# One-hot gate products of a decoder block: the gate split into two rounded parts ahead of the transposes

**Profiler page.** How to read it: one execution, slowest core, us unless ns; L and a number is a source line. 1 busy time by engine, 2 the same in 40 slices (tenths; PEclk the granted TensorE clock), 3 DMA queues, 4 the chain that set the end, 5 groups by cost and what they waited for, 6 DMA issues and landing times.

```text
span 2316.1 us, 35790 instructions
## 1 busy us (share of the span) xinstructions
PE 2232.6 (96%) x14109; PEld 1947.4 (84%) x14109; DVE 1679.5 (73%) x3265; ACT 912.4 (39%) x1592; POOL 714.9 (31%) x646
## 2 busy tenths in 40 slices
PE   6899998999999999999999999999999999999998
PEld 2687787888887789889999999888888888888887
DVE  4387775554456854269998998788878888888887
ACT  2234675223123425255555554333333333333332
POOL 0356773000000000036774334433333333333320
PEclk9999998999999999999999999999999999999999
DMA  8233441111113232244445668998989898999893
GB/s 292 89 103 110 119 128 46 29 29 33 51 47 109 91 127 74 91 132 130 134 140 163 204 214 297 362 323 317 320 314 313 320 326 316 319 342 324 317 322 122
DMA packets 224998, 442.36 MB, mean 191 GB/s; under 512 B 22423, under 2 KB 138304, under 8 KB 224576
## 3 DMA queue, kind: packets, MB, share of 16 engines
q1 hardware_dynamic: 177040, 270.19, 35.3%
q0 software_dynamic: 45568, 163.60, 19.8%
q10 hardware_dynamic: 2224, 6.29, 0.7%
HBM read 394.16 MB, written 45.88 MB: 190 GB/s over the span
## 4 chain that ended last, share of the span: by engine, by line
PE 47%; DVE 8%; ACT 1%; issue 0%; DMA 0%; POOL 0%; ACTq 0%; DVEq 0%; POOLq 0%
PE bank L2092 23%; DVE hot_j L2330 5%; PE bank L1990 5%; PE bank L2078 4%; PE bank L2076 4%; PE bank L2077 4%; PE bank L1996 2%; PE bank L1960 2%; DVE hot_i L2325 2%; PE bank L1970 2%; PE bank L2012 1%; PE bank L2060 1%; DMA vg<-in_peer_v_dram,gidx 0%; DVE o_nat L2394 0%; DVE o_nat L2393 0%
## 5 line engine op out<-in xcount | busy, mean ns | idle before, releaser
L1922 POOL TENSOR_TENSOR ua_lo<-ua,ua_hi 128x512 fp32r<-128x512 f32 x128 | 193.9, 1534 | 384.5 <-ACT ua L2127 384.2
L2092 PE MATMUL bank<-vt_hi,wg_hi 128*128 128x512 f32 x768 | 248.0, 404 | 5.0 <-DVE wg_lo L2384 4.9
L1915 POOL DMA_INDIRECT ug<-in_peer_u_dram,gidx x128 | 145.3, 1135 | 328.6 <-DVE ug L2340 325.6
L2092 PE MATMUL bank<-vt_lo,wg_hi 128*128 128x512 f32 x768 | 238.6, 392 | 0.0
L2092 PE MATMUL bank<-vt_hi,wg_lo 128*128 128x512 f32 x768 | 238.2, 391 | 0.0
L2366 DVE TENSOR_TENSOR vt_lo<-vt_raw,vt_hi 128x1024 fp32r<-128x1024 f32 x128 | 156.3, 1221 | 92.1 <-ACT vt_hi L2214 92.1
L1944 POOL DMA_INDIRECT vg<-in_peer_v_dram,gidx x128 | 131.0, 1023 | 238.1 <-DVE g_acc L2355 226.1
L1990 PE MATMUL bank<-h_hi,ua_hi 128*128 128x384 f32 x512 | 177.5, 347 | 1.9 <-ACT ha L2140 1.9
L2076 PE MATMUL bank<-h_hi,uT_hi 128*128 128x384 f32 x512 | 176.8, 345 | 0.0
L2225 ACT ACTIVATE wg_hi<-wt 128x384 fp32r<-128x384 f32 x128 | 67.3, 526 | 276.6 <-DVE wt L2379 276.6
L2214 ACT ACTIVATE vt_hi<-vt_raw 128x1024 fp32r<-128x1024 f32 x128 | 135.3, 1057 | 98.4 <-PE bank L2092 98.4
(11 more groups left out here) (451 smaller groups left out, 5506.5 us busy)
## 6 DMA issues: line engine op xcount, KB each, us to landing
u_raw<-in_peer_u_dram SPq DMA_DIRECT2D x128, 512.0 KB, 6.6
vt_raw<-in_peer_v_dram SPq DMA_DIRECT2D x128, 512.0 KB, 6.2
gates<-g_stage SPq DMA_DIRECT2D x12, 2048.0 KB, 8.4
gate<-gates SPq DMA_DIRECT2D x32, 768.0 KB, 8.1
pj_raw<-in_w_in_dram SPq DMA_DIRECT2D x16, 1024.0 KB, 5.5
ada_w<-in_w_ada_dram POOLq DMA_DIRECT2D x32, 512.0 KB, 4.7
hid_keep<-ha POOLq DMA_DIRECT2D x64, 192.0 KB, 4.3
hl<-hid_keep SPq DMA_DIRECT2D x64, 192.0 KB, 8.2
```

Source lines behind the costliest of these rows:

```text
L1915: nc.gpsimd.indirect_dma_start(ug[s % RING][:], None, u_rows, bass.IndirectOffsetOnAxis(m.gidx[:, s:s + 1].bitcast(U32), 0)).then_inc(s_ug ...
L1922: nc.gpsimd.tensor_tensor(ua_lo[b % 2][:, 4 * q:4 * q + 4, :], ua[b % 2][:, 4 * q:4 * q + 4, :], ua_hi[b % 2][:, 4 * q:4 * q + 4, :].bitca ...
L2092: ins = pe.matmul(y_bank[t][q][:], w[n % 2][:, tok], v[n % 2][:, 512 * q:512 * q + 512], start=(first and i == 0), stop=(last and i == 2))
```

**Timings so far.**

| what | value |
|---|---|
| median of 3 runs | 2317.89 us (2316.37 to 2321.61) |
| the profiled execution's own time | 2318.01 us |
| its span in the profile | 2316.1 us |
| mean granted TensorE clock | 0.983 of full speed |
| TensorE busy in the span | 2232.6 us (96%) |
| VectorE busy | 1679.5 us (73%) |
| ScalarE busy | 912.4 us (39%) |
| GpSimd busy | 714.9 us (31%) |
| products of the masks (L2060), first and last start | 1229.0 and 1426.7 us |
| hot_j masks (L2330), first and last start | 1214.0 and 1424.5 us |

**Computes.**

```python
idx = jnp.take_along_axis(cand_i, best_pos, axis=-1)      # i * 128 + j
gate = jax.nn.softmax(best_s, axis=-1)
...
ub = jnp.take(u_tab, ib, axis=0)
vb = jnp.take(v_tab, ib, axis=0)
hid = jax.nn.gelu(jnp.einsum('td,ted->te', xb, ub), approximate=False)
return jnp.einsum('te,ted->td', hid * gb, vb)
```

**Change tried.** The gate is split on VectorE, before its transpose, into a rounded part (float32r) and what is left. Both parts are transposed (four transposes and four copies a tile for three). `B` holds two masks per token, one times each part, made by one `scalar_tensor_tensor` in place of `tensor_scalar`. `A` and `B` are float32r, and two rounded products per token add up in PSUM in place of one float32 product. `B` is twice as large and partly lies where `vg` lies later, so GpSimd's later gathers wait for the last product of the stage.

```diff
-    picked = [m.at(f"picked{k}", [P, TD], 192 + 2 * k) for k in range(3)]
+    picked = [m.at(f"picked{k}", [P, TD], 192 + 2 * k) for k in range(2)]
+    g_parts = m.at("g_parts", [P, 2, TD], 196)
...
-    A = [m.at(f"hot_i{i}", [P, GT, P], 48 + 2 * i) for i in range(4)]
-    B = [m.at(f"hot_j{i}", [P, GT, P], 56 + 2 * i) for i in range(4)]
+    A = [m.at(f"hot_i{i}", [P, GT, P], 48 + 2 * i, F32R) for i in range(4)]
+    B = [m.at(f"hot_j{i}", [P, GT, 2, P], off, F32R) for i, off in enumerate((56, 60, 156, 160))]
+    pick_hi = [m.at(f"pick_hi{i}", [P, PH * TOPK], 171 + 1.5 * i, F32R) for i in range(2)]
+    pick_lo = [m.at(f"pick_lo{i}", [P, PH * TOPK], 118 + i / 2) for i in range(2)]
...
-    iT, jT, gT = picked
+    iT, jT = picked
...
             pool.wait_ge(z["pte"], NT - 1)
+            pool.wait_ge(z["gm"], GROUPS)
...
-                for k in range(3):
-                    last = pe.transpose(bank[4][:, P * k:P * k + P], pick[t % 2][:, k, :], m.ident[:])
+                for k in range(4):
+                    src = pick[t % 2][:, k, :] if k < 3 else pick_lo[t % 2][:]
+                    last = pe.transpose(bank[4][:, P * k:P * k + P], src, m.ident[:])
...
                 for t in range(GT):
-                    last = pe.matmul(bank[n % 4][:, P * t:P * t + P], A[n % 4][:, t, :], B[n % 4][:, t, :],
-                                     start=True, stop=True)
+                    for part in range(2):
+                        last = pe.matmul(bank[n % 4][:, P * t:P * t + P], A[n % 4][:, t, :], B[n % 4][:, t, part, :],
+                                         start=(part == 0), stop=(part == 1))
...
-                for k in range(3):
-                    last = nc.scalar.activation(picked[k][:, P * (t - 1):P * t], bank[4][:, P * k:P * k + P], ACT.Copy)
+                tok = slice(P * (t - 1), P * t)
+                for k, dst in enumerate((iT[:, tok], jT[:, tok], g_parts[:, 0, tok], g_parts[:, 1, tok])):
+                    last = nc.scalar.activation(dst, bank[4][:, P * k:P * k + P], ACT.Copy)
...
-                dst = pick[u][:, 2, :] if t else m.ggate[:]
-                v.tensor_tensor(dst.rearrange("p (h e) -> p h e", h=PH), best[u][:],
-                                gsum[u][:].rearrange("p (h o) -> p h o", o=1).to_broadcast([P, PH, TOPK]), ALU.mult)\
-                    .then_inc(z["e"], 1)
+                dst = pick_lo[u][:] if t else m.ggate[:]
+                if t == 3:
+                    dve.wait_ge(z["pt"], 1)
+                ins = v.tensor_tensor(dst.rearrange("p (h e) -> p h e", h=PH), best[u][:],
+                                      gsum[u][:].rearrange("p (h o) -> p h o", o=1).to_broadcast([P, PH, TOPK]), ALU.mult)
+                if t:
+                    own(dve, c, ins)
+                    own(dve, c, v.tensor_copy(pick_hi[u][:], dst))
+                    ins = v.tensor_tensor(dst, dst, pick_hi[u][:].bitcast(F32), ALU.subtract)
+                ins.then_inc(z["e"], 1)
...
-                    ins = v.tensor_scalar(B[n % 4][:, t, :], m.iota[:], jT[:, col], gT[:, col], ALU.is_equal, ALU.mult)
+                    ins = v.scalar_tensor_tensor(B[n % 4][:, t], m.iota[:].rearrange("p (o n) -> p o n", o=1)
+                                                 .to_broadcast([P, 2, P]), jT[:, col],
+                                                 g_parts[:, :, col].to_broadcast([P, 2, P]), ALU.is_equal, ALU.mult)
```

**Estimate beforehand.** It took VectorE and TensorE as both full in the mask stage, VectorE setting the pace: 92 x 2.16 = 199 us, 3 more, about 6 with waits; then 2318 + 7 = 2325 us, between 2305 and 2408.

**Effect.** The edit cost 2.3% of the run time.

The changed kernel takes 2372.24 us (median, 2369.51 to 2375.44) against 2319.75 us of the kernel before: a ratio of 1.0231, 95% interval 1.0214 to 1.0248. It is slower by about 52 us. The profiled execution, the longest of the four at 2375.44 us, has a span of 2373.6 us, 57.5 more than before.

A forecast was written before the change was run, and what follows sets the result against it.

The forecast's parts named there:

- a rival on TensorE (2404): Gate stage, TensorE: a 128-column rounded product costs a whole float32 one, 0.22 us; 86 us more, 2404 us; chance 0.35.
- both TensorE and VectorE were full in the stage: Mask stage, 1229 to 1427 us: over 100 us TensorE is busy 98.82 and VectorE 98.39, at full clock.
- priced the new mask operation at 0.39 us: VectorE, hot_j over 256 elements: 472 ns an operation, less about 80 ns overlap, about 0.39 us a token.
- a group of four tokens at 2.16: VectorE, mask stage: 0.60 us for hot_i plus 4 x 0.39 for hot_j; 92 groups take 199 us, 3 more.
- The step that failed: VectorE, mask stage: GpSimd's stretching of hot_j, from 1.10 to 3.06 us where they overlap, would go nearly away.
- The prediction named the case that came: VectorE, mask stage: if GpSimd's subtractions still hold it up, about 40 us are added instead; no chance given.
- Its rival on the same side: Gate stage, TensorE: narrow rounded product costs 0.22 us, a group gains 0.9 us, 86 us in all, 2404; chance 0.35.
- at most that: TensorE, mask stage: a group's eight narrow rounded products take at most the about 0.9 us of its eight float32 passes.
- The way to the other side: VectorE, mask stage: stretching gone, two-part operations at 0.33 us each, a group 1.92 us, 19 us less, 2299 us.

**Why the prediction was wrong in its likeliest case.**

The main cause of the measured loss is the wider mask operation on VectorE: 0.395 us a token instead of 0.255, 368 times in the stretch that counts, 51.5 us. It adds in full, because VectorE was at its limit in the gate stage and nothing was taken from it. The changed kernel with the mask narrow again took 2322.5 us, ratio 1.0014 to the kernel before; the kernel before with the wide mask alone took 2367.1 us, ratio 1.0218; the change measured 1.0231. With the same two-tensor operation over 128 elements instead of 256 the changed kernel took 2324.0 us, ratio 1.0024, so it is the width and not the kind of the operation.

- The prediction gave 2325 us as likeliest, in a range up to 2408, with slower at 0.65. It came out at 2372.2 us: the direction and the range held, but the likeliest increase of 7 us was 52 measured. That the range reached so far was owed to a rival on TensorE (2404) that turned out false, so the width of the range was in part luck.
- It said that both TensorE and VectorE were full in the stage. That was right. With GpSimd's subtractions cut short (4 of each 128 columns) the kernel before did not gain (ratio 0.9989, 0.9971 to 1.0007), as TensorE needed its 196 us anyway.
- It priced the new mask operation at 0.39 us and a group of four tokens at 2.16. Measured: 0.395 and 2.19. This step held.
- The step that failed: "I expect the stretching by GpSimd to go nearly away, since hot_i, also of two tensor operands, passes at its full speed." The hold-ups stayed: 46 us over 44 subtractions, against 44 before. The sum set a new group without hold-ups (2.16) against an old one with them (2.13) and so found 3 us where like against like, 2.19 against 1.63, gives 51.5. The prediction named the case that came, "Should GpSimd still hold VectorE up, about 40 us are added instead", but gave it no chance of its own and left it out of the likeliest time: with these 40 us its sum gives 2365, with the 46 measured 2371.
- Why the inference was unsound: rows in which hot_i (the mask of i, also made from two tensors) ran untouched beside a subtraction were taken as a property of the operation. In the row it went by, hot_i had started at 1305.21 us, just before the subtraction at 1305.26, and two of the four hot_j behind it were held. Over the whole stage before, nearly every subtraction held one mask operation that started near it, 38 times a hot_j and 4 times a hot_i; of the 12 hot_i that ran more than 0.2 us beside a subtraction 8 were untouched, and the 4 held ones took 1.05 to 1.79 us instead of 0.68, as here:

```profile
1251.47 1.67 DVE L2325 TENSOR_TENSOR hot_i<-iota,picked 128x512 f32<-128x512 f32 x1
```

- In the changed kernel 41 hot_j and 2 hot_i were held. The narrow two-tensor operation was held for 46 us, `tensor_scalar` in its place for 44, so being held does not hang on the kind of operation. The Trainium skill, GPSIMD Engine Reference, section 8 (Key points), says that GpSimd shares its SBUF interfaces with VectorE and contends with instructions in a 2-port mode or with two SBUF inputs; the trace agrees for two inputs, with 46 us over 44 subtractions. Cutting the subtractions short in the changed kernel brought it to 2335.0 us.
- Its rival on the same side, that a narrow rounded product costs as much as a whole float32 one, fell, and so did any gain on TensorE. With VectorE out of the way in both, the stage took 196.4 us with two rounded products a token and 196 with one float32 product. The prediction's "at most that" was right, in the plainest way: they cost the same.
- The way to the other side, hot_j at 0.33 us each with the stretching gone, did not happen: hot_j took 0.395 us and the stretching stayed.

The granted clock fell with the waits, from 1.00 to 0.93 and 0.95 in 100 us stretches. The rounded products did not bring that about: with the narrow mask and short subtractions they ran at a granted 1.00 with TensorE 98.87 us busy of 100, and with the wide mask and float32 products it was 0.98 and 0.95. In the stage of the changed kernel the chain of waits runs through the mask operations for 98%, so the lower clock cost next to nothing there. From 1481 to 1530 us, behind the stage, it was still 0.88; that may be part of the 3 us by which the rest of the profiled execution grew, which no run tested.

**What to carry to other kernels.**

When a sum sets a stage after against a stage before, both sides have to hold the same disturbances: price the undisturbed operation and the hold-ups apart, and carry the hold-ups over unless the whole stretch, not a few rows, shows why they should go. In this stage, where two engines were both full, work added to VectorE cost in full, and time taken from it gave nothing; that the same holds for TensorE was not tested. Splitting a float32 product into two rounded ones was no gain here at 128 columns in itself; look first at what makes its operands.

**What the runs showed of the hardware that I had not expected.**

- A rounded (float32r) product of 128 columns cost TensorE the same as half a float32 product of that width: 16 records in 1.90 us against 16 in 1.95, and stages of 196.4 and 196 us. The rounded products of 384 columns beside it followed each other after about 0.17 us, so the narrow one is not cheap for its width.
- A `tensor_scalar` and a `scalar_tensor_tensor` over the same 128 float32 elements, both with a column of SBUF as scalar, ran at 0.255 and 0.261 us. The Trainium skill, VectorE: DVE Perf Modes, section "Mode 2×_2P", says that a float32 `tensor_scalar` in SBUF can run at two elements a cycle where two-tensor operations cannot; no such difference is to be seen here.
- GpSimd was at times very slow in turn. In the changed kernel with short subtractions, two pairs of 128 x 16 elements took 22.0 and 22.3 us, where single ones take 0.2 to 1.1. The first pair ended at 1341.98 us, just after VectorE's unbroken run of mask operations ended at 1341.72 us (it then waited 4.88 us for TensorE), the second at 1436.11, after VectorE's run ended at 1435.85. That GpSimd waited for a gap in VectorE's operations fits this, but no run tested it, and the trace does not tell why the other pairs got through beside just such runs.
